# Modulation totals by transposes and a VectorE row sum, in place of products with a column of ones

## The diff under test

`ada_total` makes four transposes of 128x128 blocks of the accumulator into the first 512 columns of the PSUM bank, where four products with a column of ones wrote four columns at an address that depends on the loop index. VectorE then reads the 128 x 512 result once per tile and sums each block along its rows into four columns of `mod`. This read stands where VectorE used to wait for the total alone, ahead of the first piece of the next tile, and for the last tile in `take_mod`. TensorE waits for the read of the tile before it overwrites the bank. `take_mod` adds the bias in place. The strips of the first 8 tiles are as before.

```diff
-        ada_sum = sem("ada_sum")
+        ada_sum, ada_read = sem("ada_sum"), sem("ada_read")
...
             def ada_total(g, i, tb):
 
                 a, n = g.a0 + tb // g.rider, g.ada_tiles(g.body)
-                pe.wait_ge(ada_done, 4 * (a - g.a0 + g.d0 + 1) + per(i, 4 * n))
+                d = a - g.a0 + g.d0
+                pe.wait_ge(ada_done, 4 * (d + 1) + per(i, 4 * n))
+                if d:
+                    pe.wait_ge(ada_read, d + per(i, n))
                 for b in range(BLK):
-                    last = mm(bank[3][:, bass.ds(per(i, BLK * n) + BLK * a + b, 1)],
-                              ada_acc[ada_buffer(g, a)][:, b * P:(b + 1) * P], ones[:, 0:1], True, True)
+                    last = nc.tensor.transpose(bank[3][:, b * P:(b + 1) * P], ada_acc[ada_buffer(g, a)][:, b * P:(b + 1) * P], ident)
                 last.then_inc(ada_sum, 1)
...
+            ada_reads = [0]
+
+            def read_ada(d):
+
+                if d < ada_reads[0]:
+                    return
+                ada_reads[0] += 1
+                a = STRIP_TILES + d
+                dve.wait_ge(ada_sum, d + 1)
+                v.tensor_reduce(mod[:, BLK * a:BLK * a + BLK], in_chunks(bank[3]), AX.X, ALU.add).then_inc(ada_read, 1)
+
             def ada_piece(g, i, tb, q):
...
                 if e == 0 and d:
 
-                    dve.wait_ge(ada_sum, d + per(i, n))
+                    read_ada(d + per(i, n) - 1)
...
-            def take_mod(a0, a1, src=None):
-
-                dve.wait_ge(ada_sum, a1 - STRIP_TILES)
+            def take_mod(a0, a1):
+
+                read_ada(a1 - STRIP_TILES - 1)
+                dve.wait_ge(ada_read, a1 - STRIP_TILES)
                 m = slice(BLK * a0, BLK * a1)
-                src = bank[3][:, m] if src is None else src
-                v.tensor_tensor(mod[:, m], src, vec("ada_b", 0, 6 * DC)[:, m], ALU.add).then_inc(mod_ready, 1)
+                v.tensor_tensor(mod[:, m], mod[:, m], vec("ada_b", 0, 6 * DC)[:, m], ALU.add).then_inc(mod_ready, 1)
```

## The program it belongs to

```python
c_act = jax.nn.silu(c)                                       # (1, 2048)
mod = (c_act @ ada_w[l] + ada_b[l]).reshape(B, 6, D)[:, :, None, :]
shift_m, scale_m, gate_m, shift_f, scale_f, gate_f = [mod[:, i] for i in range(6)]
h = rmsnorm(x, norm_mix_g[l]) * (1.0 + scale_m) + shift_m
x = x + gate_m * token_mix(h, ...)
h = rmsnorm(x, norm_ffn_g[l]) * (1.0 + scale_f) + shift_f
x = x + gate_f * swiglu(h, ffn_w_in[l], ffn_w_down[l])
```

## Where the time went without the edit

| | before |
|---|---|
| time, median of 3 | 2808.32 us |
| the profiled execution's own time, and its span | 2808.1 us, 2806.3 us |
| TensorE busy (PE) | 2703.6 us, 96% |
| weight loads (PEld, overlap PE) | 2358.1 us, 84% |
| VectorE busy (DVE) | 1745.8 us, 62% |
| ScalarE busy (ACT) | 1221.6 us, 44% |
| chain that ended last | PE 87%, DVE 7%, ACT 3%, DMA 2%, issue 1% |
| TensorE busy from 217 to 360 us | 141.99 of 143.00 us |
| TensorE busy from 360 to 860 us | 478.91 of 500.00 us |
| TensorE busy from 860 to 1230 us | 359.55 of 370.00 us |

### Its profile

How to read it: one execution, slowest core, us unless ns; L and a number is a source line. 1 busy time by engine, 2 the same in 40 slices (tenths; PEclk the granted TensorE clock), 3 DMA queues, 4 the chain that set the end, 5 groups by cost and what they waited for, 6 DMA issues and landing times.

```text
span 2806.3 us, 37031 instructions
## 1 busy us (share of the span) xinstructions
PE 2703.6 (96%) x15376; PEld 2358.1 (84%) x15376; DVE 1745.8 (62%) x2103; ACT 1221.6 (44%) x1656; POOL 12.5 (0%) x24
## 2 busy tenths in 40 slices
PE   8989989999999999999999999999999999899998
PEld 6889877888978878888888888888998898799876
DVE  7866786767675577764545544456656556645764
ACT  6436444443444433443443344345344443544553
POOL 0000000000000000000000000000000000000000
PEclk9989999999999999999999999999999999999999
DMA  9987715888677348855555555565555555564233
GB/s 338 368 297 262 283 60 210 300 284 291 218 274 176 106 156 281 292 171 185 190 192 186 195 192 195 182 207 181 181 176 173 173 176 184 186 188 155 86 121 120
DMA packets 317032, 574.76 MB, mean 205 GB/s; under 512 B 22447, under 2 KB 61687, under 8 KB 315592
## 3 DMA queue, kind: packets, MB, share of 16 engines
q1 hardware_dynamic: 314034, 561.56, 59.1%
q0 software_dynamic: 2368, 10.77, 1.1%
q10 hardware_dynamic: 470, 0.16, 0.0%
HBM read 568.24 MB, written 4.21 MB: 204 GB/s over the span
## 4 chain that ended last, share of the span: by engine, by line
PE 87%; DVE 7%; ACT 3%; DMA 2%; issue 1%; SPq 0%; ACTq 0%; DVEq 0%
PE tile_ps L977 80%; PE misc_ps L977 5%; DVE w_lo L1966 2%; ACT w_hi L1503 1%; DMA w_raw<-in_w_in 1%; DMA w_raw<-in_w_mem_kv 1%; DVE probs_t L2057 1%; PE misc_ps L1313 1%; PE misc_ps L1148 1%; DVE stats L2258 0%; PE misc_ps L1386 0%; DVE probs_t L2037 0%; ACT mem_t L1716 0%; DVE strip_wide L2057 0%; DVE nsa_probs L2254 0%
## 5 line engine op out<-in xcount | busy, mean ns | idle before, releaser
L1966 DVE TENSOR_TENSOR w_lo<-w_raw,w_hi 128x1024 fp32r<-128x1024 f32 x866 | 1017.7, 1217 | 837.3 <-ACT w_hi L1503 834.8
L1503 ACT ACTIVATE w_hi<-w_raw 128x1024 fp32r<-128x1024 f32 x866 | 865.8, 1048 | 1207.1 <-PE tile_ps L977 1148.4
L977 PE MATMUL tile_ps<-w_hi,h_hi 128*128 128x512 f32 x1440 | 450.4, 394 | 7.9 <-DVE w_lo L1966 7.1
L977 PE MATMUL tile_ps<-w_lo,h_hi 128*128 128x512 f32 x1440 | 445.1, 390 | 0.0
L977 PE MATMUL tile_ps<-w_hi,h_lo 128*128 128x512 f32 x1440 | 444.9, 390 | 0.0
L977 PE MATMUL tile_ps<-h_hi,w_hi 128*128 128x256 f32 x1776 | 301.3, 289 | 23.8 <-DVE h_lo L2317 10.4
L977 PEld LDWEIGHTS tile_ps<-w_hi,h_hi 128*128 128x128 f32 x1440 | 269.3, 189 | 64.5 <-DVE w_lo L1966 8.8
L977 PEld LDWEIGHTS tile_ps<-w_lo,h_hi 128*128 128x128 f32 x1440 | 271.2, 188 | 57.0
L977 PEld LDWEIGHTS tile_ps<-w_hi,h_lo 128*128 128x128 f32 x1440 | 271.2, 188 | 57.0
L977 PE MATMUL tile_ps<-h_hi,w_lo 128*128 128x256 f32 x1776 | 295.3, 286 | 0.0
L977 PE MATMUL tile_ps<-h_lo,w_hi 128*128 128x256 f32 x1776 | 294.3, 285 | 0.0
(11 more groups left out here) (381 smaller groups left out, 2462.1 us busy)
## 6 DMA issues: line engine op xcount, KB each, us to landing
w_raw<-in_w_in SPq DMA_DIRECT2D x89, 1024.0 KB, 5.0
w_raw<-in_ffn_w_in SPq DMA_DIRECT2D x88, 1024.0 KB, 4.9
w_raw<-in_ada_w SPq DMA_DIRECT2D x80, 1024.0 KB, 5.0
w_raw<-in_w_out SPq DMA_DIRECT2D x48, 1024.0 KB, 5.1
w_raw<-in_ffn_w_down SPq DMA_DIRECT2D x44, 1024.0 KB, 5.0
w_raw<-in_b_w_in SPq DMA_DIRECT2D x33, 1024.0 KB, 5.3
w_raw<-in_a_w_in SPq DMA_DIRECT2D x32, 1024.0 KB, 5.4
w_raw<-in_w_kv SPq DMA_DIRECT2D x24, 1024.0 KB, 5.0
```

Source lines behind the costliest of these rows:

```text
L977: return nc.tensor.matmul(o, l, r, start=start, stop=stop, skip_group_check=True)
L1503: f(w_hi[s_ % 2][:, hf], w_raw[r % 4][:, hf], ACT.Copy).then_inc(cut_hi, 1)
L1966: ins = v.tensor_tensor(w_lo[s_ % 2][:, hf], w_raw[r % 4][:, hf], f32(w_hi[s_ % 2][:, hf]), ALU.subtract)
```

## Forecast, written ahead of the run

The prediction took TensorE to set the time, with VectorE mattering only where it finishes a cut (w_lo) too late. Its terms: 2808.3 - 5.3 + 1.6 + 0.4 = 2805.0 us, range 2800.5 to 2808.5.

## On the chip

About level: a run takes 0.15% less time than it did.

The changed kernel takes 2805.09 us (median of 19 runs, 2802.23 to 2807.54) against 2808.80 us for the kernel before (median of 19 runs, 2807.53 to 2811.87). The ratio is 0.9985, with a 95% interval of 0.9979 to 0.9991, so the gain lies between 2.5 and 5.9 us.

What follows compares the result with a forecast made beforehand.

Steps and rivals of the forecast that it cites:

- TensorE's saving: At the totals in TensorE's stream: four transposes save 0.41 us per tile, about 13 of 16 count, 5.3 us off.
- eight transposes elsewhere: Same block shape, holding TensorE's stream for 0.79 us (1259.68 to 1260.47); four should hold it about 0.40 us.
- VectorE's read in slack but for a few tiles: 16 row reductions, 11 us busy, nearly all in slack; two or three tiles with a residual take give back about 1.6 us.
- The first MLA query product: Before the first MLA cut at 857.33 VectorE is the path already: reduction less the shorter total costs 0.4 us more.
- The sum: Whole kernel: 2808.3 - 5.3 + 1.6 + 0.4 = 2805.0 us, a change inside 0.2% (chance 0.72).
- The way to 2813 us: Reduction in the path at all 16 tiles: 11 us in against 6.6 saved at most; slower by over 0.2%: 0.08.

## Looking back

### Why the prediction was right

**The main cause.** The kernel is 3.7 us faster (2808.80 to 2805.09; ratio 0.9985, 0.9979 to 0.9991) because each total of a modulation tile, the sum over the partitions that stands in TensorE's stream, holds TensorE for 0.36 us in place of 0.81, at 12 of 16 tiles with ready work behind. Four float32 products are eight recorded passes, four transposes are four, and the number of passes sets the time, whether one column moves or 128. Each recorded pass has one weight load, so the runs do not tell which of the two sets the pace of 0.10 us. With the transposes written as products with the identity, at the same addresses, the total took 0.81 us again and the kernel 2807.64 us. With five sets per total in each form, the kernel with transposes took 2826.99 us and that with identity products 2867.43.

**TensorE's saving, forecast as 0.41 us per total at 13 of 16 totals, 5.3 us.** The mechanism was right. The size came from eight transposes elsewhere that took 0.79 us; four of them take 0.36 us and not half of 0.79, so a total saves 0.46 us. The number of places was one too high. The forecast left out three totals behind which TensorE waits for another engine anyway: at the decays, at the key rotation ahead of the first MLA query product (its cost stands below), and at the feed-forward norm. The norm of the query latent is a fourth, which it had not listed. There the wait for ScalarE rose from 0.85 to 1.19 us and the stretch from total to next product stayed 1.79 us. Twelve totals at 0.46 us make 5.5 us.

**VectorE's read in slack but for a few tiles, forecast as 1.6 us at two or three tiles with a residual take ahead.** The 16 reads take 684 ns each, 10.9 us, where a reduction of the same shape had given 686; VectorE's busy time rose by 10 us (1745.8 to 1755.8). Nearly all of it cost nothing. The tile in w_out did what was said: TensorE waits there for VectorE's cut (the low part, w_lo, of the next weight piece), 0.41 us as idle time, and from that total to the next it loses 0.70 us (the stretch takes 45.54 us; before, with a total that was 0.46 us longer, it took 45.30), where 0.65 had been forecast for such a tile. It was the only one of its kind, and two or three had been forecast. The other wait came at a place that the forecast did not name: ahead of mla_ckv, where VectorE comes straight from a norm and TensorE waits for its first cut, that wait grew from 2.85 to 3.45 us. Together 1.3 us, against the 1.6 forecast; that they come so near is in part luck, as one of the two places was not foreseen. With the read cut down to one element per block, both went back (a wait of 2.91 us, and none).

**The first MLA query product, forecast as 0.4 us more.** The wait for its cut rose from 4.02 to 4.66 us, but it starts earlier; from the start of the total to that product it is 5.68 us after (855.59 to 861.27) and 5.52 before (854.32 to 859.84), 0.16 us more. VectorE is in the path there, as forecast, and the size was too high: by the forecast's own terms, a read of 0.69 us less 0.41 us of shorter total, it would have been 0.28 us.

**The sum.** By the rows: 5.5 - 1.3 - 0.16 = 4.0 us of gain, forecast 3.3, measured 3.7 (2.5 to 5.9). Some steps missed by a little: one place too many, 0.05 us per total too few, and 0.5 us too much given back in all. The first two nearly cancel, which is luck, and the time can't tell 3.3 from 4.0. The forecast range, 2800.5 to 2808.5 us, is also wider than the gain.

**The way to 2813 us, the read in the path at all tiles.** It did not happen. With a read of the same shape, from a constant in SBUF, added at the same 16 places of the kernel before, the kernel took 2807.64 us (ratio 1.0002, 0.9993 to 1.0011), and the waits for a cut rose by 0.58 us ahead of mla_ckv and 0.52 us at the first MLA query product; 11 us more would have been 2820. Most tiles stand where VectorE then waits for ScalarE's half of the cut: the idle time of VectorE ahead of its cuts fell from 837.3 to 828.6 us, by 8.7 us.

**The read's speed.** The Trainium skill, "VectorE: DVE Perf Modes", in its perf-mode tier table, gives `tensor_reduce` a single speed for float32 in SBUF and for any source in PSUM. The runs agree: 684 ns from PSUM, 681 ns from a constant in SBUF, both float32.

### What to carry to other kernels

Small float32 operations between large products were paid by their passes here and not by their columns: one moving column or 128 made no difference (0.81 us for eight passes either way), and a transpose is half the passes of a product. When such work moves to an engine with slack, look at the few places where that engine comes straight from a norm, a take or a total into the cut that the next product waits for: 16 reads of 0.68 us cost about 1.5 us here, at three places. An idle time ahead of a product can be less than what the place costs (0.41 and 0.70 us in w_out), so the stretch from start to start is the one to compare. And count a saving on the leading engine only at places where ready work follows.

### What the runs showed of the hardware that was not expected

- With a row of 40 one-column passes TensorE's granted clock fell from 1.00 to 0.50, that is from 2.4 to 1.2 GHz, with no idle time of the engine before it fell. After the first row, of 4.4 us, it fell within 2 us, and most later rows took 5.6 us or more, as it fell within them; in the 13 us from the start of such a total it was 0.74 at most places. 40 passes of 128 columns over the same time left it at 1.00 (0.93 and 0.87 at two totals where TensorE soon waits for another engine), and so did eight one-column passes in 0.81 us. The two kernels, with the same number of passes, were 36.6 us apart (2904.03 against 2867.43), and the granted clock over the run was 0.968 against 0.986; the one with the identity has the changed kernel's reads and its fixed addresses besides. So many one-column products in a row cost twice here: their own time, and the clock of what follows.
- 20 transposes in 2.10 us left the granted clock at 1.00 in the 13 us from the start of 13 of the 16 totals (0.76 to 0.96 at the three where TensorE soon waits for another engine). The Trainium skill, "TensorE: Matmul & The Clock Gate", part 4, "PE-mode transpose", says that the full clock doesn't engage for transposes. In these runs a clock that was at 2.4 GHz stayed there; longer rows of transposes were not tried. The same section gives about 275 ns for one of 128x128 in one kernel's context, where it speaks of bf16; the trace has 272 ns (270 to 273) in float32.
- The Trainium skill, "FP8 and Floating Point Precision", "TensorE Precision Notes", says that a true float32 product takes four passes. The trace records two per product, 0.10 us apart; whether each of them is more than one pass inside the array can't be seen here.
- Passes after the first few cost a little more: 0.81 us for eight and 4.38 us for 40 (0.109 each), 0.36 us for four transposes and 2.10 us for 20. It fits the forecast's miss: half of eight transposes (0.79 us) is 0.04 us more than four took. What is behind it was not tested.
